# A decoder trunk on eight cores: in the second layer's expert mixer, acts and gates meet on chip instead of through DRAM

## The chip, the cores and the metric

The kernel runs on the 8 cores of one Trainium2 chip, as one program on eight sets of tokens. No core waits for another: each computes its own 128 rows of the output and whatever earlier tokens these need. The metric is the time of one execution in microseconds on the device, which is that of the slowest core; the median of the runs is compared.

## What is computed

Two layers. The first mixes tokens by a short convolution, the second by dilated attention; each then has a mixer of 16,384 experts (PEER), and a gated embedding:

```python
def peer_channel_mixer(h, w_q, sub_keys, u, v):
    q = (hf @ w_q).astype(jnp.float32).reshape(n_tok, PEER_HEADS, 2, PEER_HALF)
    sub = jnp.einsum('thpc,hpkc->thpk', q, sub_keys.astype(jnp.float32))
    top_s, top_i = lax.top_k(sub, PEER_TOPK)
    ...
    gates = jax.nn.softmax(best_s, axis=-1)
    def token_block(args):
        xb, idx, g = args
        act = jnp.einsum('cd,ced->ce', xb, u[idx], preferred_element_type=jnp.float32)
        a = (g * jax.nn.gelu(act, approximate=False)).astype(xb.dtype)
        return jnp.einsum('ce,ced->cd', a, v[idx])
```

An expert is a pair of keys (128 x 128). Per token 8 heads choose 16 experts each. The kernel does not gather rows of `u` and `v`: it computes the acts of all 16,384 experts with dense products, builds a dense table of gates that is zero where no head chose the expert, multiplies the two, and multiplies the result by all of `v`.

## The kernel before

Products are made of two float32r halves (`w_hi`, `w_lo`) and three matmuls each (`three`, L250 to L257). Weights stream in chunks of 128 x 2048 (1 MiB) through five slots `raw`, loaded by SyncE (`load_chunk`, L206). ScalarE rounds a chunk to its high half (`split_hi`, L226), VectorE subtracts to get the low half (`split_lo`, L237), TensorE multiplies. A slot of `raw` is free again once its low half is made.

The change concerns the second layer's mixer, whose tokens are the core's own 128 (`OWN`, `span.by_rows` true). It has two long stretches of 64 chunks each.

`expert_acts` streams `u`. A chunk holds the weights for half of a "four", the acts of four second keys. Every second chunk ScalarE takes the finished four out of PSUM through Gelu into `act_rows` (L849). Two fours later TensorE turns it (`turn_rows`, L1001) into a PSUM bank, ScalarE copies that to a slot of `acts_ring` (L858), and ScalarE's queue stores it to the DRAM tensor `expert_acts` (L820). Beside the first 40 chunks VectorE finds the top 16 of each head (the router). From chunk 40 (`H`) on the gates are built, 8 tokens (a pair of quads) at a time, 16 pairs in 23 steps. VectorE and ScalarE write one-hot rows (`hot_rows`: L973 one instruction and L979 eight; `one_hot`: L869 four and L873 one). TensorE multiplies them into a quad's PSUM bank, four tokens by 128 x 128 (L1035). ScalarE copies each quad to the table `sub`, which holds all 128 x 128 cells of a partition (L884, two for a pair). `hot_rows(j + 1)` waits until pair `j` has been multiplied, since there is room for one pair of one-hot rows.

`expert_sum` streams `v`. SyncE loads the acts back from DRAM into `a_raw` (L1108), 8 keys at a time (512 KiB) and four loads ahead, in its one queue between the chunks of `v`. VectorE multiplies them with the gates (`a_gate`, L1178), ScalarE rounds to `a_hi` (L1150), VectorE makes `a_lo` (L1185), TensorE accumulates into two banks `y`.

Each engine runs its own list of instructions in the order in which its block is written; the loops over `k` set it, and semaphores tie the engines together.

Of the kernel before, what the change touches and what calls it, by code (L numbers as in the profile page):

```python
# [113 lines left out]
class Kernel:  # L114
    def __init__(self, nc, ctx, a):
# [26 lines left out]
        self.acts = {s: nc.dram_tensor(f"expert_acts{s.width}", (NKEY, P, s.width), F32, kind="Internal").ap() for s in (SEEN, OWN)}  # L142
# [394 lines left out]
    def peer(self, layer, span, next_src):  # L537
# [4 lines left out]
        with ExitStack() as kept, ExitStack() as ctx:  # L542
            ring = self.tensor(f"acts_ring{layer}", [P, RING, self.per_store(span) * span.width], ctx=kept)


            sub = self.tensor(f"sub{layer}", [P, NKEY * P if span.by_rows else 2 * NKEY * GT], ctx=kept if span.by_rows else ctx)
# [34 lines left out]
            self.expert_acts(layer, span, h_hi, h_lo, u, sub, v, ring)  # L581
            ctx.close()
            self.expert_sum(layer, span, v, next_src, sub)
# [128 lines left out]
    def expert_acts(self, layer, span, h_hi, h_lo, u_src, sub, v_src, ring):  # L712
# [40 lines left out]
        g_stored = [c(f"gates_stored{r}") for r in range(2)]  # L753

# [3 lines left out]
        acts, gates = self.acts[span], self.gates  # L758
        with ExitStack() as ctx:
# [11 lines left out]
            gt = sub[:].rearrange("p (i t) -> p i t", t=W) if span.by_rows else sub[:].rearrange("p (r i t) -> p r i t", r=2, t=GT)  # L771
# [12 lines left out]
            def quad_gates(q):  # L784
                at = q * QUAD % (W if span.by_rows else GT)
                of_group = gt if span.by_rows else gt[:, q * QUAD // GT % 2]
                return of_group[:, :, at:at + QUAD]

            with self.nc.Block() as block:
                @block.sync  # L790
                def _(sp):
# [3 lines left out]
                    for r in range(RING):  # L795
                        sp.wait_ge(ring_sem[r].sem, ring_sem[r].base + 16 * (len(range(r, stores, RING)) - 1))
# [9 lines left out]
                def _(act):  # L806
# [44 lines left out]
                    def turned_out_rows(k):  # L851
# [23 lines left out]
                    def gates_out(j):  # L875
# [51 lines left out]
                    store_acts(stores - 1)  # L927

                @block.vector
                def _(dve):  # L930
# [51 lines left out]

                    for j in range(pairs_ahead):
# [3 lines left out]
                    for k in range(H, total):  # L987
                        if k > H:
                            low(k + 1 + ahead)
                        for j in pairs_at(k):  # L990
                            hot_rows(j + pairs_ahead)
                    dve.wait_ge(quad_out.sem, quad_out.base + W // QUAD)

                @block.tensor
                def _(pe):
                    def turn_rows(n):
                        pe.wait_ge(rows_ready.sem, rows_ready.base + n + 1)

                        pe.wait_ge(out.sem, out.base + n - 1)
# [24 lines left out]
                    def quads(j):  # L1024
                        if j >= pairs:
                            return
                        for q in quads_of(j):
# [4 lines left out]
                            pe.wait_ge(quad_out.sem, quad_out.base + q + 1 - QBANKS)  # L1032
                            for r in range(QUAD):
# [25 lines left out]
            for s, n in ((done, per_chunk * total), (out, outs * stores),  # L1059
                         *((ring_sem[r], 16 * len(range(r, stores, RING))) for r in range(RING)), (rows_ready, turned_fours), (four_turned, turned_fours),  # L1060
# [7 lines left out]
    def expert_sum(self, layer, span, v_src, next_src, gates_here):  # L1068
# [11 lines left out]
        slots = 4 if span.by_rows else 2  # L1080
        loads = 1 if span.by_rows else 2
# [5 lines left out]
        acts, gates = self.acts[span], self.gates  # L1087
# [823 lines left out]
```

## Time and profile before

| | us |
|---|---|
| median of 3 runs (lowest, highest) | 2174.28 (2170.06, 2177.43) |
| the profiled execution's own time | 2183.64 |
| span of its slowest core, core 4 | 2181.9 |
| spans of the other cores | 2159.0 to 2174.5 |
| busy on core 4: TensorE, VectorE, ScalarE | 1928.7, 1378.5, 1052.7 |

The page is of core 4. A core's span runs from its first instruction to its last; 1.7 us of the execution lie outside the slowest one. On core 4 `expert_acts` of the second layer lies at about 1624 to 1903 us, `expert_sum` at 1910 to 2143 us, and the gated embedding after it up to the end. Times in a timeline are microseconds from the core's own start. The durations of matmuls overlap, since one starts before the one ahead has drained.

### The profile page before, as it was taken

Reading aid. Unit: us, or ns where it says so; the run is one execution under the profiler, and the core shown is the slowest. Engines: PE = TensorE matmul, PEld = TensorE weight load, DVE = VectorE, ACT = ScalarE, POOL = GpSimd, SP = SyncE. Lnnn points to the kernel's source line nnn. Section 1 sums busy time; section 2 is a strip of 40 time slices with the busy share of each in tenths; the row PEclk is TensorE's granted clock in tenths of the full one; section 3 lists DMA queues with packets and bytes.
Section 4 is the critical chain, followed back from the end, with each engine's and each line's share of the span. In section 5 each row is a group of like instructions: output and inputs, shape, how many; then the busy total and the mean of one; then the engine's idle time right before and its main releaser. Section 6 shows DMA issues by size and latency. Waiting matters only on the chain. (4 is left out here: it accounts for less than half of the span.)

```text
span 2181.9 us, 27947 instructions; the slowest of 8 cores (2159.0 to 2181.9 us)
## 1 busy us (share of the span) xinstructions
PE 1928.7 (88%) x11108; PEld 1766.0 (81%) x11108; DVE 1378.5 (63%) x2313; ACT 1052.7 (48%) x1252; POOL 58.3 (3%) x51
## 2 busy tenths in 40 slices
PE   5977999999999968999999978877678889888886
PEld 4976999999999968999999976765456678766664
DVE  2264288998766635555555534458668888777785
ACT  4233443445777633333333333234556569756564
POOL 0000000010000000000000000000200010000000
PEclk9998999999999988999999989988999878888998
DMA  5332355656576677777777512324269887799993
GB/s 193 99 114 97 116 187 189 205 178 194 191 232 239 199 255 248 238 240 242 243 240 241 200 37 104 136 91 170 98 230 311 282 269 236 245 303 312 316 320 135
DMA packets 141569, 445.99 MB, mean 204 GB/s; under 512 B 9600, under 2 KB 97664, under 8 KB 98944
## 3 DMA queue, kind: packets, MB, share of 16 engines
q1 hardware_dynamic: 105696, 393.87, 54.1%
q10 hardware_dynamic: 35744, 50.34, 6.7%
q8 instruction: 88, 1.44, 0.3%
q14 instruction: 41, 0.34, 0.1%
HBM read 393.33 MB, written 50.86 MB: 204 GB/s over the span
## 5 line engine op out<-in xcount | busy, mean ns | idle before, releaser
L237 DVE TENSOR_TENSOR w_lo<-raw,w_hi 128x2048 fp32r<-128x2048 f32 x236 | 573.8, 2433 | 445.8 <-ACT w_hi L226 408.4
L226 ACT ACTIVATE w_hi<-raw 128x2048 fp32r<-128x2048 f32 x236 | 451.4, 1913 | 374.1 <-PE y L257 195.0
L257 PE MATMUL acc_pu<-h_hi_p,w_lo 128*128 128x320 f32 x1024 | 316.3, 309 | 0.0
L255 PE MATMUL y<-a_hi,w_hi 128*128 128x320 f32 x688 | 215.3, 313 | 26.9 <-DVE a_lo L1185 19.5
L255 PE MATMUL acc_pu<-h_hi_p,w_hi 128*128 128x320 f32 x688 | 215.1, 313 | 1.6 <-PEq L592 1.6
L256 PE MATMUL y<-a_lo,w_hi 128*128 128x320 f32 x688 | 214.8, 312 | 0.0
L257 PE MATMUL y<-a_hi,w_lo 128*128 128x320 f32 x688 | 214.7, 312 | 0.0
L256 PE MATMUL acc_pu<-h_lo_p,w_hi 128*128 128x320 f32 x688 | 212.8, 309 | 0.0
L257 PEld LDWEIGHTS acc_pu<-h_hi_p,w_lo 128*128 128x128 f32 x1024 | 192.3, 188 | 0.0
L836 ACT ACTIVATE acts_ring<-acc_pu 128x320 f32<-128x320 f32 x128 | 56.0, 437 | 225.4 <-PE acc_pu L257 220.6
L255 PEld LDWEIGHTS y<-a_hi,w_hi 128*128 128x128 f32 x688 | 131.1, 191 | 27.4 <-issue 19.7
L237 DVE TENSOR_TENSOR w_lo_v<-raw,w_hi_v 128x2048 fp32r<-128x2048 f32 x42 | 96.2, 2290 | 80.6 <-ACT w_hi_v L226 80.6
L226 ACT ACTIVATE w_hi_v<-raw 128x2048 fp32r<-128x2048 f32 x42 | 80.4, 1914 | 112.3 <-PE y L257 92.0
L256 PEld LDWEIGHTS y<-a_lo,w_hi 128*128 128x128 f32 x688 | 131.2, 191 | 0.0
L257 PEld LDWEIGHTS y<-a_hi,w_lo 128*128 128x128 f32 x688 | 131.0, 190 | 0.0
L255 PEld LDWEIGHTS acc_pu<-h_hi_p,w_hi 128*128 128x128 f32 x688 | 129.3, 188 | 2.0 <-issue 1.8
L256 PEld LDWEIGHTS acc_pu<-h_lo_p,w_hi 128*128 128x128 f32 x688 | 129.3, 188 | 0.0
L979 DVE TENSOR_SCALAR hot<-iota,picks_turned 128x128 f32<-128x128 f32 x448 | 119.7, 340 | 0.0
L1035 PE MATMUL quad<-hot 128*128 128x128 f32 x896 | 114.1, 283 | 1.2 <-ACT hot L873 1.2
L1035 PEld LDWEIGHTS quad<-hot 128*128 128x128 f32 x896 | 111.9, 199 | 3.2 <-ACT hot L873 1.9
L255 PE MATMUL acc_pu<-h_hi_p,w_hi_pu 128*128 128x320 f32 x336 | 105.1, 313 | 0.0
L255 PE MATMUL y<-w_hi,a_hi 128*128 128x512 f32 x172 | 74.6, 433 | 34.4 <-DVE w_lo L237 26.1
(348 smaller groups left out, 4133.4 us busy)
## 6 DMA issues: line engine op xcount, KB each, us to landing
raw<-in_peer_u SPq DMA_DIRECT2D x128, 1024.0 KB, 6.9
raw<-in_peer_v SPq DMA_DIRECT2D x128, 1024.0 KB, 12.5
expert_acts<-acts_ring ACTq DMA_DIRECT2D x64, 320.0 KB, 3.8
expert_gates<-sub ACTq DMA_DIRECT2D x10, 2048.0 KB, 9.0
a_raw<-expert_acts SPq DMA_DIRECT2D x15, 1280.0 KB, 7.6
a_gate<-expert_gates SPq DMA_DIRECT2D x15, 1280.0 KB, 13.4
raw<-in_peer_wq SPq DMA_DIRECT2D x16, 1024.0 KB, 6.7
raw<-in_a_w_in SPq DMA_DIRECT2D x12, 1024.0 KB, 6.1
```

The source lines that it names most:

```text
L226: act.activation(self.hi(k), self.raw[:, c % RAW, :], ACT.Copy).then_inc(self.hi_ready, 1)
L237: eng.tensor_tensor(self.lo(k), self.raw[:, c % RAW, :], self.hi(k).bitcast(F32), ALU.subtract).then_inc(self.lo_of[c][0], 1)
L255: pe.matmul(out, lhi, rhi, start=first, stop=False)
L256: pe.matmul(out, lhi, rlo, start=False, stop=False)
L257: return pe.matmul(out, llo, rhi, start=False, stop=last)
L836: act.activation(ring[:, k % RING, b * W:(b + 1) * W], bank[n % 4][:, 0:W], ACT.Gelu).then_inc(out.sem, 1)
L979: placed = dve.tensor_scalar(oh2[:, q % OHS, r, :], self.iota[:], turned[:, 1, t2:t2 + 1], turned[:, 2, t2:t2 + 1], ALU.is_equal, ALU.mult)
L1035: last = pe.matmul(token, oh1[:, q % OHS, r, :], oh2[:, q % OHS, r, :], start=True, stop=True)
```

## The change

A tensor `weighed` of 128 x 128 x 128 (keys by tokens on each partition) takes the place of `acts_ring`, of `expert_acts` in DRAM and of the table of gates, in the second layer only. A cell of it is reached by one four (its acts) and one quad (its gates). Which of the two arrives first is counted out ahead of time (`meetings`). ScalarE copies the cells that nothing has reached yet, VectorE multiplies the others by what stands in PSUM. For each four and each quad the cells are so split into a part for ScalarE and a part for VectorE: the fours 0 to 18 are copied whole, the quads of pair 0 then multiply 76 of their 128 keys and copy 52, those of pair 15 multiply 116 and copy 12, and the fours from 29 on are multiplied whole. `expert_sum` reads `weighed` where it read `a_raw`, with no load and no multiply. The first layer's lists are unchanged.

```diff
-            ring = self.tensor(f"acts_ring{layer}", [P, RING, self.per_store(span) * span.width], ctx=kept)
-            sub = self.tensor(f"sub{layer}", [P, NKEY * P if span.by_rows else 2 * NKEY * GT], ctx=kept if span.by_rows else ctx)
+            ring = None if span.by_rows else self.tensor(f"acts_ring{layer}", [P, RING, self.per_store(span) * span.width], ctx=kept)
+            weighed = self.tensor(f"weighed{layer}", [P, NKEY, P], ctx=kept) if span.by_rows else None
+            sub = self.tensor(f"sub{layer}", [P, PH * 2 * NKEY if span.by_rows else 2 * NKEY * GT], ctx=ctx)
...
+        order, seen = [], {"four": 0, "pair": 0}
+        def leaves(kind, n):
+            order.append((kind, n, seen["pair" if kind == "four" else "four"]))
+            seen[kind] += 1
+        def fours(k):
+            if k % 2 == 0 and k >= 2 * lag:
+                leaves("four", k // 2 - lag)
+        for k in range(H + 1):
+            fours(k)
+        for k in range(H, total):
+            now = pairs_at(k)
+            for j in now[:1]:
+                leaves("pair", j)
+            fours(k + 1)
+            for j in now[1:]:
+                leaves("pair", j)
+        for k in range(total + 2, total + 2 * lag, 2):
+            fours(k)
+        assert seen == {"four": total // 2, "pair": pairs}
+        return order
...
+        four_met, quad_met = c("fours_multiplied"), c("quads_multiplied")
+        there = {} if not span.by_rows else {(kind, n): had for kind, n, had in self.meetings(pairs, pairs_at, H, total, LAG)}
+        tokens_there = lambda n: PAIR * there["four", n]
+        keys_there = lambda q: 4 * there["pair", q // 2]
+        fours_copied = lambda n: sum(tokens_there(m) < P for m in range(n))
+        fours_met = lambda n: sum(tokens_there(m) > 0 for m in range(n))
...
+            def quad_in_psum(q, keys=slice(0, NKEY)):
+                return quad_bank[q % QBANKS][:].rearrange("p (t i) -> p i t", t=QUAD)[:, keys, :]
+            def four_acts(n, tokens):
+                return weighed[:, 4 * n:4 * (n + 1), tokens]
+            def four_in_psum(n, tokens):
+                return bank[2 + n % 2][:].rearrange("p (b t) -> p b t", t=P)[:, :, tokens]
...
                         n = k // 2 - LAG
+                        tokens = slice(tokens_there(n), P)
+                        if tokens.start == P:
+                            return
                         act.wait_ge(four_turned.sem, four_turned.base + n + 1)
-                        ring_free(n)
-                        act.activation(ring[:, n % RING, :], bank[2 + n % 2][:], ACT.Copy).then_inc(out.sem, 1)
-                        store_acts(n - 1)
+                        act.activation(four_acts(n, tokens), four_in_psum(n, tokens), ACT.Copy).then_inc(out.sem, 1)
...
-                            act.activation(quad_gates(q), quad_bank[q % QBANKS][:].rearrange("p (t i) -> p i t", t=QUAD),
-                                           ACT.Copy).then_inc(quad_out.sem, 1)
+                            keys = slice(keys_there(q) if span.by_rows else 0, NKEY)
+                            act.activation(quad_gates(q, keys), quad_in_psum(q, keys), ACT.Copy).then_inc(quad_out.sem, 1)
...
+                    def gates_met(j):
+                        for q in quads_of(j):
+                            keys = slice(0, keys_there(q))
+                            dve.wait_ge(quad_out.sem, quad_out.base + q + 1)
+                            dve.wait_ge(out.sem, out.base + fours_copied(keys.stop // 4))
+                            dve.tensor_tensor(quad_gates(q, keys), quad_gates(q, keys), quad_in_psum(q, keys), ALU.mult).then_inc(quad_met.sem, 1)
+                    def acts_met(k):
+                        if k % 2:
+                            return
+                        n = k // 2 - LAG
+                        tokens = slice(0, tokens_there(n))
+                        if tokens.stop == 0:
+                            return
+                        if tokens.stop < P:
+                            dve.wait_ge(out.sem, out.base + fours_copied(n + 1))
+                        else:
+                            dve.wait_ge(four_turned.sem, four_turned.base + n + 1)
+                        dve.wait_ge(quad_out.sem, quad_out.base + tokens.stop // QUAD)
+                        dve.tensor_tensor(four_acts(n, tokens), four_acts(n, tokens), four_in_psum(n, tokens), ALU.mult).then_inc(four_met.sem, 1)
...
+                        if span.by_rows:
+                            for j in now[:1]:
+                                gates_met(j)
+                            acts_met(k + 1)
+                            for j in now[1:]:
+                                gates_met(j)
+                    for k in range(total + 2, total + 2 * LAG, 2) if span.by_rows else ():
+                        acts_met(k)
...
-                        pe.wait_ge(out.sem, out.base + n - 1)
+                        if n >= 2:
+                            pe.wait_ge(out.sem, out.base + fours_copied(n - 1))
+                            pe.wait_ge(four_met.sem, four_met.base + fours_met(n - 1))
...
+                            if span.by_rows and q >= QBANKS:
+                                pe.wait_ge(quad_met.sem, quad_met.base + q + 1 - QBANKS)
...
+                def whole(h):
+                    g, j = divmod(h, 2)
+                    return weighed[:, h * PER:(h + 1) * PER, :] if span.by_rows else a_raw[:, g % slots, half_of(j), :]
...
-                        for g in range(slots):
+                        for g in range(0 if span.by_rows else slots):
                             load_a(g)
                         for k in range(total):
                             if k + RAW < total:
                                 self.load_chunk(sp, k + RAW, v_src[k + RAW])
-                            if k % PER == 0 and k // PER + slots < G:
+                            if not span.by_rows and k % PER == 0 and k // PER + slots < G:
...
-                            act.activation(a_hi[:, g % 2, half_of(j), :], a_raw[:, g % slots, half_of(j), :], ACT.Copy).then_inc(a_hi_n.sem, 1)
+                            act.activation(a_hi[:, g % 2, half_of(j), :], whole(h), ACT.Copy).then_inc(a_hi_n.sem, 1)
...
-                            if h >= 2 * G:
+                            if h >= 2 * G or span.by_rows:
```


Where the gates are built, VectorE's list around the seventh and eighth pair reads so before. The names: `w_lo` and `w_lo_pu` are slots for low halves, `hot` are one-hot rows.

```order
L237 TENSOR_TENSOR w_lo_pu<-raw,w_hi_pu 128x2048
L973 TENSOR_TENSOR hot<-iota,picks_turned 128x512
L979 TENSOR_SCALAR hot<-iota,picks_turned 128x128 x8
L237 TENSOR_TENSOR w_lo<-raw,w_hi 128x2048
L973 TENSOR_TENSOR hot<-iota,picks_turned 128x512
L979 TENSOR_SCALAR hot<-iota,picks_turned 128x128 x8
L237 TENSOR_TENSOR w_lo<-raw,w_hi 128x2048
```

The same steps of VectorE after the change (a pair's hot rows are now followed by the multiplies of the pair before it, `quad` for gates and `acc_pu` for acts being what is read from PSUM):

```order
L237 TENSOR_TENSOR w_lo_pu<-raw,w_hi_pu 128x2048
L1018 TENSOR_TENSOR hot<-iota,picks_turned 128x512
L1024 TENSOR_SCALAR hot<-iota,picks_turned 128x128 x8
L1034 TENSOR_TENSOR weighed<-weighed,quad 128x88x4 x2
L1049 TENSOR_TENSOR weighed<-weighed,acc_pu 128x4x48
L237 TENSOR_TENSOR w_lo<-raw,w_hi 128x2048
L1018 TENSOR_TENSOR hot<-iota,picks_turned 128x512
L1024 TENSOR_SCALAR hot<-iota,picks_turned 128x128 x8
L1034 TENSOR_TENSOR weighed<-weighed,quad 128x92x4 x2
L237 TENSOR_TENSOR w_lo<-raw,w_hi 128x2048
L1049 TENSOR_TENSOR weighed<-weighed,acc_pu 128x4x56
```

Two quad multiplies stand behind each pair's hot rows and one act multiply behind most second steps; between them and the next hot rows stands a low half, as before.

SyncE's list from the end of `u` through `v` before:

```order
L206 DMA raw<-in_peer_u 128x2048 x59
L206 DMA raw<-in_peer_v 128x2048 x5
L789 UNCONDITIONAL_BRANCH
L1103 UNCONDITIONAL_BRANCH
L1108 DMA a_raw<-expert_acts 128x4x128 x2
L1108 DMA a_raw<-expert_acts 128x8x128 x3
L206 DMA raw<-in_peer_v 128x2048
L1108 DMA a_raw<-expert_acts 128x8x128
L206 DMA raw<-in_peer_v 128x2048 x4
```

and after:

```order
L206 DMA raw<-in_peer_u 128x2048 x59
L206 DMA raw<-in_peer_v 128x2048 x5
L832 UNCONDITIONAL_BRANCH
L1192 UNCONDITIONAL_BRANCH
L206 DMA raw<-in_peer_v 128x2048 x59
L206 DMA raw<-in_ple_wg 128x2048 x4
```

The 17 loads of acts (two of 4 keys, 15 of 8) have left the queue; the last two rows of before, one load and four chunks, went on in that pattern to the end of the loads. In VectorE's list of that stretch the 32 multiplies (L1178) are gone and nothing is put in their place:

```order
L1270 TENSOR_TENSOR a_lo<-weighed,a_hi 128x512 x2
L237 TENSOR_TENSOR w_lo<-raw,w_hi 128x2048
L237 TENSOR_TENSOR w_lo_v<-raw,w_hi_v 128x2048
L237 TENSOR_TENSOR w_lo<-raw,w_hi 128x2048
L1270 TENSOR_TENSOR a_lo<-weighed,a_hi 128x512
```

where before it began:

```order
L1178 TENSOR_TENSOR a_raw<-a_raw,sub 128x512
L1185 TENSOR_TENSOR a_lo<-a_raw,a_hi 128x512
L1178 TENSOR_TENSOR a_raw<-a_raw,sub 128x512
L1185 TENSOR_TENSOR a_lo<-a_raw,a_hi 128x512
L1178 TENSOR_TENSOR a_raw<-a_raw,sub 128x512
L237 TENSOR_TENSOR w_lo<-raw,w_hi 128x2048
```

Three multiplies no longer stand ahead of the first low half of the stretch.

## Rows read from the trace of the kernel before

**Rows 1.** The page, busy time by engine on core 4.
```profile
PE 1928.7 (88%) x11108; PEld 1766.0 (81%) x11108; DVE 1378.5 (63%) x2313; ACT 1052.7 (48%) x1252; POOL 58.3 (3%) x51
```

**Rows 2.** Span and granted clock of two cores.
```profile
core 3: 2174.5 us, clock 0.939
core 4: 2181.9 us, clock 0.937
```

**Rows 3.** Busy time by window, core 4: gates being built, then `expert_sum`.
```profile
core 4: us, PE busy (x) PEld busy (x) DVE busy (x) ACT busy (x) POOL busy (x), PEclk, DMA share, GB/s
1792.00:1898.00 106.00, 105.63 (x558) 93.73 (x558) 93.25 (x166) 94.51 (x155) 0.00 (x0) 0.84 0.76 241
1910.00:2143.00 233.00, 199.15 (x768) 152.80 (x768) 182.64 (x128) 139.49 (x95) 0.00 (x0) 0.93 0.94 316
```

**Rows 4.** The same view of core 3 while its gates are built.
```profile
core 3: us, PE busy (x) PEld busy (x) DVE busy (x) ACT busy (x) POOL busy (x), PEclk, DMA share, GB/s
1803.00:1895.00 92.00, 91.17 (x545) 79.46 (x544) 88.72 (x158) 90.21 (x147) 0.00 (x0) 1.00 0.83 269
```

**Rows 5.** Tile `quad`, first and last start: core 3, then core 4.
```profile
L1035 PE MATMUL quad<-hot x256: 270/275/347, 1802.9 to 1895.4; 128*128 128x128 f32 x128
L1035 PE MATMUL quad<-hot x256: 271/308/419, 1793.7 to 1897.3; 128*128 128x128 f32 x128
```

**Rows 6.** Tile `y`, first and last start: core 3, then core 4.
```profile
L255 PE MATMUL y<-w_hi,a_hi x172: 392/396/792, 1908.9 to 2134.1; 128*128 128x512 f32 x172
L255 PE MATMUL y<-w_hi,a_hi x172: 392/396/796, 1910.3 to 2142.0; 128*128 128x512 f32 x172
```

**Rows 7.** Group of instructions while gates are built, core 4.
```profile
L884 ACT ACTIVATE sub<-quad 128x512 f32<-128x512 f32 x32 | 17.2, 586 | 0.9 <-PE quad L1035 0.9
```

**Rows 8.** Timeline of core 3, VectorE from one low half to the next.
```profile
1851.88 2.29 DVE L237 TENSOR_TENSOR w_lo<-raw,w_hi 128x2048 fp32r<-128x2048 f32 x1
...
1854.09 0.68 DVE L973 TENSOR_TENSOR hot<-iota,picks_turned 128x512 f32<-128x512 f32 x1
...
1854.69 2.14 DVE L979 TENSOR_SCALAR hot<-iota,picks_turned 128x128 f32<-128x128 f32 x8
...
1856.96 2.29 DVE L237 TENSOR_TENSOR w_lo<-raw,w_hi 128x2048 fp32r<-128x2048 f32 x1
```

**Rows 9.** Group on core 4: VectorE with one operand in PSUM.
```profile
L1204 DVE TENSOR_TENSOR x_own<-x_own,y 128x512 f32<-128x512 f32 x2 | 1.3, 682 | 0.7 <-PE y L257 0.7
```

**Rows 10.** Timeline of core 4 from the last turned four to the first `y`.
```profile
1901.48 0.66 PE L1001 MATMUL acc_pu<-ident,act_rows 128*128 128x128 f32 x4 [0.25 <-ACT act_rows L849]
1902.80 0.60 ACT L858 ACTIVATE acts_ring<-acc_pu 128x512 f32<-128x512 f32 x1 [0.88 <-DMA expert_acts<-acts_ring]
...
1904.21 5.37 SPq L1108 DMA_DIRECT2D a_raw<-expert_acts  x5
1908.07 0.69 DVE L1178 TENSOR_TENSOR a_raw<-a_raw,sub 128x512 f32<-128x512 f32 x1 [9.55 <-DMA a_raw<-expert_acts]
...
1909.45 0.69 DVE L1185 TENSOR_TENSOR a_lo<-a_raw,a_hi 128x512 fp32r<-128x512 f32 x1 [0.69 <-ACT a_hi L1150]
...
1910.29 0.77 PE L255 MATMUL y<-w_hi,a_hi 128*128 128x512 f32 x1 [8.15 <-DVE a_lo L1185]
```

**Rows 11.** Waits of core 4, 1900 to 2140 us.
```profile
ACT w_hi L226 <- DMA raw<-in_peer_v: 50.2, 27, 6.4
```

**Rows 12.** Timelines of core 4: SyncE's last load of acts, two chunks on ScalarE.
```profile
2079.11 0.38 SPq L1108 DMA_DIRECT2D a_raw<-expert_acts  x1
...
2090.32 1.91 ACT L226 ACTIVATE w_hi<-raw 128x2048 fp32r<-128x2048 f32 x1
...
2137.91 1.92 ACT L226 ACTIVATE w_hi<-raw 128x2048 fp32r<-128x2048 f32 x1 [0.53 <-DMA raw<-in_ple_wg]
```

**Rows 13.** Busy time by window near the end of `expert_sum`: core 4, then core 7.
```profile
2100.00:2115.00 15.00, 14.04 (x58) 10.25 (x58) 13.48 (x10) 10.79 (x7) 0.00 (x0) 1.00 1.00 335
2100.00:2115.00 15.00, 14.64 (x63) 11.22 (x62) 14.39 (x9) 11.23 (x8) 0.00 (x0) 1.00 0.99 349
```

More of the change, by code:

```diff
@@ L580, in peer @@
                 self.sub_scores(qT, keys, keys_sem, sub, layer, span)
-            self.expert_acts(layer, span, h_hi, h_lo, u, sub, v, ring)
+            self.expert_acts(layer, span, h_hi, h_lo, u, sub, v, ring, weighed)
             ctx.close()
-            self.expert_sum(layer, span, v, next_src, sub)
+            self.expert_sum(layer, span, v, next_src, weighed)
     def sub_scores(self, qT, keys, keys_sem, sub, layer, span):
@@ L710, in per_store, with meetings, expert_acts @@
         return 4 if span.by_rows else 2
-    def expert_acts(self, layer, span, h_hi, h_lo, u_src, sub, v_src, ring):
+    def meetings(self, pairs, pairs_at, H, total, lag):
+        order, seen = [], {"four": 0, "pair": 0}
[18 more added lines that the diff above has]
+        return order
+    def expert_acts(self, layer, span, h_hi, h_lo, u_src, sub, v_src, ring, weighed):
         c = self.counter
@@ L757, in expert_acts @@
         OHS = 2 * pairs_ahead
-        acts, gates = self.acts[span], self.gates
+        acts, gates = self.acts, self.gates
         with ExitStack() as ctx:
@@ L793, in _ @@
                         self.load_chunk(sp, k + RAW, u_src[k + RAW] if k + RAW < total else v_src[k + RAW - total])
-                    for r in range(RING):
+                    for r in range(0 if span.by_rows else RING):
                         sp.wait_ge(ring_sem[r].sem, ring_sem[r].base + 16 * (len(range(r, stores, RING)) - 1))
@@ L926, in _ @@
                         turned_out_rows(k)
-                    store_acts(stores - 1)
+                    if not span.by_rows:
+                        store_acts(stores - 1)
                 @block.vector
@@ L1058, in expert_acts @@
             turned_fours = fours if span.by_rows else 0
[L1059 to L1060 removed]
+            for s, n in ((done, per_chunk * total), (out, fours_copied(fours) if span.by_rows else outs * stores),
+                         *((ring_sem[r], 0 if span.by_rows else 16 * len(range(r, stores, RING))) for r in range(RING)),
+                         (four_met, fours_met(fours) if span.by_rows else 0), (quad_met, nq if span.by_rows else 0), (rows_ready, turned_fours), (four_turned, turned_fours),
                          (routed, 1), (exped, 1), (gated, 1), (turned_n, 3), (turned_out, 3),
@@ L1066, in expert_acts, with expert_sum @@
             self.end()
-    def expert_sum(self, layer, span, v_src, next_src, gates_here):
+    def expert_sum(self, layer, span, v_src, next_src, weighed):
         c = self.counter
@@ L1078, in expert_sum @@
         done, a_n, a_hi_n, a_lo_n = (c(n) for n in ("ys_done", "a_gated", "a_hi_ready", "a_lo_ready"))
-        slots = 4 if span.by_rows else 2
-        loads = 1 if span.by_rows else 2
+        slots = 2
+        loads = 0 if span.by_rows else 2
         a_in = [c(f"a_in{r}") for r in range(slots)]
@@ L1086, in expert_sum @@
         last_stored = G - -(-RING * self.per_store(span) // SET)
-        acts, gates = self.acts[span], self.gates
+        acts, gates = self.acts, self.gates
         with ExitStack() as ctx:
@@ L1091, in expert_sum @@
                 self.begin(total, next_src is not None, ctx2, f"v{layer}", (3, 3))
-                a_raw = self.tensor(f"a_raw{layer}", [P, slots, SET, W], ctx=ctx2)
+                a_raw = None if span.by_rows else self.tensor(f"a_raw{layer}", [P, slots, SET, W], ctx=ctx2)
                 if not span.by_rows:
@@ L1225, in _ @@
                             last.then_inc(done.sem, 1)
-            for s, n in ((done, total), (first_in, 16 * loads), (a_n, 2 * G), (a_hi_n, 2 * G), (a_lo_n, 2 * G), *((r, 16 * loads * G // slots) for r in a_in)):
+            for s, n in ((done, total), (first_in, 16 * loads), (a_n, 0 if span.by_rows else 2 * G), (a_hi_n, 2 * G), (a_lo_n, 2 * G), *((r, 16 * loads * G // slots) for r in a_in)):
                 s.base += n
```

34 lines of the change are left out of this document (17 added, 17 removed).

## The prediction, made before the changed kernel was timed

> **What bounds the kernel now.** I read the page first: TensorE is busy for 1928.7 of 2181.9 us [rows 1], but that is a mean over stages with different limits, so the two stretches that the change touches are read by window and by core. The profiled execution took 2183.64 us, its slowest core's span is 2181.9 and 1.7 lie around it; the median of the runs is 2174.28, and what I sum up for the spans I take off the median as it stands.
>
> The first stretch builds the gates beside the last 23 chunks of `u`. It comes in two kinds. On core 4 it lasts from 1793.7 to 1897.3, 103.6 us, and on core 3 from 1802.9 to 1895.4, 92.5 us [rows 5]. Core 4's granted TensorE clock there is 0.84, and TensorE is busy 105.63 of 106 us while VectorE does 93.25 and ScalarE 94.51: TensorE sets the end [rows 3]. Core 3's clock is 1.00, and VectorE is busy 88.72 and ScalarE 90.21 of 92 [rows 4]: these two set it, beside a TensorE that is just keeping up. The reader is to see that VectorE has 12.8 us to spare on core 4 and 3.3 on core 3. In its timeline core 3's VectorE has no gap from one low half to the next: 1851.88 to 1856.96, that is 5.08 us for a low half and one pair's hot rows [rows 8].
>
> The second stretch, `expert_sum`, runs from the first `y` to the last: 231.7 us on core 4, 225.2 on core 3 [rows 6]. No compute engine is full (TensorE 199, VectorE 183, ScalarE 139 of 233) but the DMA engines are, 0.94 at 316 GB/s [rows 3]. ScalarE waits 50.2 us for chunks of `v` in one group of rows alone [rows 11]. That is 67.1 MB of `v` and 8.4 MB of acts through one queue. Where no acts are left to load (the last such load is issued at 2079.11) 15 chunks go from 2090.32 to 2137.91, 3.17 us each [rows 12], at 335 to 349 GB/s with the DMA engines at 1.00 [rows 13]. Over the whole stretch it is (231.7 - 5.1) / 63 = 3.60 us a chunk, where 5.1 is what lies outside the first and last low-half rounding (from 2137.91 to the last `y` at 2142.0, and 1.0 at the start).
>
> Between them lies a handover through DRAM: the last four is turned by 1902.14, its copy ends at 1903.40, SyncE issues the load at 1904.21, VectorE multiplies at 1908.07 and the first `y` comes at 1910.29 [rows 10], 8.15 us with TensorE idle.
>
> **Part 1, VectorE gets the multiplies where it is fullest.** 16,384 cells of a partition are multiplied either way. Before, that was 32 instructions in `expert_sum`. Now it is 45 instructions, all beside the gates: 32 for quads (304 to 464 cells each) and 13 for fours. Ahead of the last quad product lie 30 and 10 of them, 11,328 + 2,592 = 13,920 cells. A cell's price: 2048 in 2.29 us and 512 in 0.68 [rows 8] give 1.05 ns a cell and 0.15 us on top of an instruction; back to back, 512 cells take 0.60 from start to start, 0.07 on top. With one operand in PSUM 512 cells take 682 ns [rows 9], the same. So 13,920 x 1.05 = 14.6, and 40 x 0.07 to 0.15 = 2.8 to 6.0, together 17.4 to 20.6; I take 19. On core 3 nothing hides it: 92.5 + 19 = 111.5. If all of its 3.3 idle microseconds were used the growth is 14, and if each of the 15 pairs met a new wait of 0.4 us (two thirds of a 512-cell instruction) it is 25.
>
> The new waits: VectorE now waits for ScalarE's copy of the quad and of the four. Behind that wait stand the next low half, and TensorE behind it. I expect it mostly met already, since VectorE first does the next hot rows, 0.60 + 2.27 = 2.87 us [rows 8], after the products of the pair, while ScalarE needs from there one 512-cell instruction and two copies, which are now shorter than the 586 ns of a full one [rows 7]. ScalarE is relieved: a quad's copy falls from 512 cells to between 208 and 48. TensorE waits for a quad's bank two pairs later and for a four's bank two fours later, which is further off than VectorE's own delay.
>
> With VectorE the bound, TensorE's clock no longer matters here: a step of low half, hot rows and multiplies is 5.08 + about 1.2 = 6.3 us. So core 4 also ends at about 111.5, which for it is only +7.9.
>
> **Part 2, the handover.** After the last turned four VectorE multiplies it (0.69 and some 0.05 to start), the engines cross into the next block (1903.40 to 1904.21, 0.81), ScalarE rounds 512 cells (0.66 with its start) and VectorE's subtraction to TensorE takes 0.84 [rows 10]: 3.05 in place of 8.15, so -5.1. VectorE's leftovers of the last pair (1.2 us) and of four 29 (0.7) hide behind TensorE's last chunk. Were they not hidden, 2 us would be lost.
>
> **Part 3, `expert_sum`.** The loads of acts leave the queue, with 32 multiplies on VectorE that had slack here. What is late next is the chunk itself. I take 3.1 us a chunk, just under the 3.17 of the rows without acts, since five chunks are staged at the start and VectorE no longer has its multiply (it was busy 13.48 to 14.39 of 15 us in that window [rows 13]). 63 x 3.1 + 5.1 = 200.4: core 4 -31.3, core 3 -24.8. Upper end 3.2, if the clock of that window (1.00) falls to the stretch's mean of 0.93 and TensorE's 14.04 of 15 grow with it: +6. Lower end 3.17 x 14.04 / 15 = 2.97, TensorE without a gap: -8.
>
> The Trainium skill, HBM Reference, section Specifications (TRN2), gives each core of a pair about 358 GB/s when both stream; by that figure a chunk of 1.05 MB takes 2.93 us and the sum would come out 11 us lower. The trace's 349 GB/s stays below it, and I go by the trace.
>
> **Part 4, edits with one answer.** 32 stores of 256 KiB leave ScalarE's queue. No instruction that waits for `u` is held up by transfers in my rows, so I count nothing; the order listing shows the loads gone, so that the change does not do what it says is excluded. The first layer is the same.
>
> **The sum.** Core 3: 2174.5 [rows 2] + 19 - 5.1 - 24.8 = 2163.6. Core 4: 2181.9 + 7.9 - 5.1 - 31.3 = 2153.4. The slowest core changes: cores whose clock was full while gates were built gain least. From 2181.9 to 2163.6 is -18.3. Off the median, 2174.3 - 18.3 = 2156; in a run whose slowest core was already of core 3's kind the gain is only 10.9, so I say **2157**.
>
> **The rivals.** (a) VectorE pays for the quads' shape. A quad is read with 512 bytes between neighbours in PSUM and met in `weighed` in runs of four cells, and no VectorE row of before does that. For it speaks no measured row. Against it: ScalarE copies a quad in that very shape in 586 ns [rows 7] and a contiguous four in 600 [rows 10]. If VectorE took double time for a cell of a quad, 11,328 x 1.05 = +11.9: 2169. The Trainium skill, SBUF — State Buffer, section Door 1: The DMA port swizzle, says that SBUF has lines of 16 bytes and PSUM of 8, and that each access that crosses to a new line pays; by that rule the quad multiplies would be the dear ones. ScalarE's rows do not bear it out.
>
> (b) Better: `v` streams at TensorE's pace of 2.97 us, -8, and VectorE's added work half fits its gaps, -3: 2146.
>
> (c) Slower: `v` does not speed up. Then what holds a chunk at 3.60 us is not the acts in the queue but the turnaround of the five slots of `raw` (a slot comes free only with its low half, and is then loaded again). Core 3: 2174.5 + 19 - 5.1 = 2188.4, core 4 2184.7; against the slowest core that is +6.5, against a median run whose slowest core was like core 3 +13.9. I put it at 2184. It turns the sign on core 3 from (225.2 - 13.9 - 5.1) / 63 = 3.27 us a chunk on. Against it speak the 15 chunks at 3.17 with the same five slots [rows 12]; for it, that other cores may then have been past their peak, though core 7 shows 349 GB/s in the same window as core 4 its 335 [rows 13].
>
> **How the numbers follow.** Forecast 0.62 (its own range 2147 to 2167), rival (a) 0.17, (b) 0.13, (c) 0.08. A difference of 0.3%, 6.5 us, is about what a measurement of this kernel can tell from no change. Faster holds the forecast, (b) and a third of (a), the part where a cell costs half again and not double: 0.81. Within 0.3%: the rest of (a), 0.11. Slower: 0.08. The range: the bounds of the forecast for the slowest core are +6 +6 and -5 -8, but seldom all at once; down to (b) and a little below, up past (a): 2144 to 2172.
>
> **What would show it.** Multiplies of quads at (cells x 1.05 + 150) ns. First to last quad product 108 to 117 us on every core, whatever its clock, with VectorE at 95% or more and TensorE idle between steps. `y` starting 3 us after the last turned four. No wait for acts; 3.0 to 3.2 us a chunk of `v`, DMA share near 1.00. I am wrong if quad multiplies take 0.9 us or more, if ScalarE's copies make VectorE wait for over 6 us in all, if the gates stretch passes 120 us, or if a chunk of `v` takes more than 3.27 us.

## The result, and the profile after

The changed kernel takes 2139.7 us, median of 4 runs (lowest 2136.75, highest 2222.87), beside 2172.2 for the kernel before in the same session. The ratio is 0.985, 95% interval 0.983 to 0.988. One of the four executions, 2222.87, fell in a state in which the cores of one die run longer at a lower clock, so the ratio, and the comparisons of times below, use undisturbed executions alone. The kernel is faster by some 32 us where 15 to 18 were forecast, and 2139.7 lies below the forecast range of 2144 to 2172.

Spans of four cores, to be read against [rows 2] (all eight lie between 2124.0 and 2135.0; before, between 2159.0 and 2181.9):

```profile
core 0: 2131.8 us, clock 0.958
...
core 3: 2124.0 us, clock 0.959
core 4: 2133.5 us, clock 0.953
...
core 7: 2135.0 us, clock 0.956
```

The page after (core 7; compare [rows 1]) has less TensorE time and the same VectorE time, since the multiplies only moved:

```profile
span 2135.0 us, 27916 instructions; the slowest of 8 cores (2124.0 to 2135.0 us)
...
PE 1904.4 (89%) x11108; PEld 1739.3 (81%) x11108; DVE 1377.2 (65%) x2326; ACT 1040.8 (49%) x1249; POOL 58.3 (3%) x51
...
DMA packets 108016, 429.20 MB, mean 201 GB/s; under 512 B 8816, under 2 KB 64112, under 8 KB 65392
```

The last line read on the page before:

```profile
DMA packets 141569, 445.99 MB, mean 204 GB/s; under 512 B 9600, under 2 KB 97664, under 8 KB 98944
```

16.8 MB less, half of it stores and half loads, and 33,553 packets less. 32,768 of these are of 512 bytes or more and under 2 KB, and 32,768 pieces of 512 bytes are just the 16.8 MB.

**The gates stretch.** Tile `quad`, first and last start, core 3 and then core 4 (compare [rows 5]), then the windows of core 4 and core 7 (columns as in [rows 3]):

```profile
L1119 PE MATMUL quad<-hot x256: 270/275/348, 1781.4 to 1885.0; 128*128 128x128 f32 x128
```
```profile
L1119 PE MATMUL quad<-hot x256: 270/275/377, 1789.2 to 1893.2; 128*128 128x128 f32 x128
```
```profile
1790.00:1894.00 104.00, 95.97 (x550) 80.46 (x549) 104.00 (x198) 81.67 (x148) 0.00 (x0) 1.00 0.63 217
```
```profile
1790.00:1894.00 104.00, 95.80 (x546) 80.32 (x545) 103.78 (x201) 82.61 (x149) 0.00 (x0) 1.00 0.60 214
```

Every core now takes 103.6 to 104.0 us. VectorE is busy all the time, TensorE is not, ScalarE has 22 us to spare, and the granted clock is 1.00 everywhere. Core 3, at full clock before, grew by 11.1 (from 92.5), core 4 by 0.4 (from 103.6, at 0.84).

VectorE's steps on core 7 (compare [rows 8]; between these lines nothing of VectorE is left out):

```profile
1844.87 2.33 DVE L237 TENSOR_TENSOR w_lo<-raw,w_hi 128x2048 fp32r<-128x2048 f32 x1
1847.07 0.73 DVE L1018 TENSOR_TENSOR hot<-iota,picks_turned 128x512 f32<-128x512 f32 x1
1847.68 2.19 DVE L1024 TENSOR_SCALAR hot<-iota,picks_turned 128x128 f32<-128x128 f32 x8
1849.73 1.06 DVE L1034 TENSOR_TENSOR weighed<-weighed,quad 128x384 f32<-128x384 f32 x2
1850.66 0.49 DVE L1049 TENSOR_TENSOR weighed<-weighed,acc_pu 128x288 f32<-128x288 f32 x1
1851.02 2.33 DVE L237 TENSOR_TENSOR w_lo<-raw,w_hi 128x2048 fp32r<-128x2048 f32 x1
```

The column of starts says more than that of durations. From low half to hot rows it is 2.20 us, hot rows to multiply 2.66, two multiplies of 384 cells 0.93, one of 288 cells 0.36. From start to start a multiply so costs cells / 0.96 ns and 0.065 us on top, and low half with hot rows 4.86 where [rows 8] have 5.08. The group of the four quads of 384 cells:

```profile
L1034 DVE TENSOR_TENSOR weighed<-weighed,quad 128x384 f32<-128x384 f32 x4 | 2.1, 592 | 0.0
```

**The handover**, the three engines of core 7 (compare [rows 10]):

```profile
1898.99 0.66 PE L1083 MATMUL acc_pu<-ident,act_rows 128*128 128x128 f32 x4 [0.25 <-ACT act_rows L892]
1899.68 0.69 DVE L1049 TENSOR_TENSOR weighed<-weighed,acc_pu 128x512 f32<-128x512 f32 x1 [0.22 <-PE acc_pu L1083]
...
1900.95 1.15 ACT L1239 ACTIVATE a_hi<-weighed 128x512 fp32r<-128x512 f32 x2 [2.01 <-PEq L832]
1901.61 1.29 DVE L1270 TENSOR_TENSOR a_lo<-weighed,a_hi 128x512 fp32r<-128x512 f32 x2 [1.24 <-ACT a_hi L1239]
...
1902.45 0.47 PE L255 MATMUL y<-w_hi,a_hi 128*128 128x512 f32 x1 [2.80 <-DVE a_lo L1270]
```

TensorE waits 2.80 us where it waited 8.15. No DMA stands in the chain any more.

**`expert_sum`.** Tile `y`, core 3 and then core 4 (compare [rows 6]), and the windows of core 4, the whole stretch and 15 us of it (compare [rows 3] and [rows 13]):

```profile
L255 PE MATMUL y<-w_hi,a_hi x172: 387/396/628, 1892.7 to 2084.2; 128*128 128x512 f32 x172
```
```profile
L255 PE MATMUL y<-w_hi,a_hi x172: 393/396/632, 1900.8 to 2094.1; 128*128 128x512 f32 x172
```
```profile
1903.00:2094.00 191.00, 185.33 (x760) 139.42 (x759) 161.71 (x94) 135.53 (x93) 0.00 (x0) 1.00 0.98 335
2040.00:2055.00 15.00, 14.49 (x60) 10.77 (x60) 12.60 (x8) 10.11 (x8) 0.00 (x0) 1.00 0.99 346
```

191.5 us on core 3, 193.3 on core 4 (before 225.2 and 231.7). By the prediction's formula, (stretch - 5.1) / 63, that is 2.96 to 3.00 us a chunk on the eight cores, at 334 to 339 GB/s, and it holds from end to end. ScalarE still waits for the chunks, but never long (core 7; us in all, times, longest; compare [rows 11]):

```profile
ACT w_hi L226 <- DMA raw<-in_peer_v: 31.2, 34, 1.9
```

Added up, as means of the eight cores in us:

| | before | after | difference |
|---|---|---|---|
| start to first turned four | 1640.3 | 1636.7 | -3.6 |
| to the first quad product | 152.5 | 150.8 | -1.7 |
| first to last quad product | 98.7 | 103.7 | +5.0 |
| last quad product to first `y` | 12.7 | 7.7 | -5.0 |
| first to last `y` | 226.6 | 192.9 | -33.7 |
| last `y` to the end | 39.7 | 39.4 | -0.3 |
| span | 2170.4 | 2131.2 | -39.2 |

### The profile page after: what moved, and what is told of

It is laid out like the page before. It is cut to its first block and busy times, and to the rows that moved or that the text cites. A ratio compares the mean times of both kernels' runs of the same rounds, so it can differ in the third digit from the quotient of the medians.

```text
span 2135.0 us, 27916 instructions; the slowest of 8 cores (2124.0 to 2135.0 us)
## 1 busy us (share of the span) xinstructions
PE 1904.4 (89%) x11108; PEld 1739.3 (81%) x11108; DVE 1377.2 (65%) x2326; ACT 1040.8 (49%) x1249; POOL 58.3 (3%) x51
## 5 line engine op out<-in xcount | busy, mean ns | idle before, releaser
L1119 PEld LDWEIGHTS quad<-hot 128*128 128x128 f32 x896 | 106.9, 191 | 12.5 <-issue 10.2
L257 PE MATMUL y<-a_hi,w_lo_v 128*128 128x320 f32 x336 | 103.9, 309 | 0.0
```

Of the source, the lines that this page charges most:

```text
L257: return pe.matmul(out, llo, rhi, start=False, stop=last)
L1119: last = pe.matmul(token, oh1[:, q % OHS, r, :], oh2[:, q % OHS, r, :], start=True, stop=True)
```

## The experiments

Each profile is read by the same stretches. A ratio is that to the kernel before, run in the same session; experiments 2, 3 and 9 are read from their profiled executions alone.

**1. The bytes back in the queue.** The changed kernel, with the loads that the change took away, now idle:

```diff
+ idle_acts = self.tensor(f"idle_acts{layer}", [P, 4, SET, W], ctx=ctx2) if span.by_rows else None
...
+ sp.dma_start(idle_acts[:, r], acts[g * SET:(g + 1) * SET, :, 0:W].rearrange("i p t -> p i t")).then_inc(idle_in[r].sem, 16)
```

> The changed kernel, with as many bytes loaded back in expert_sum of the second layer as before (16 loads of 8 keys by 128 tokens, 512 KiB each, from the first layer's acts in DRAM, in the places of SyncE's list where the loads of acts stood), into a buffer that nobody reads. Theory A (the bytes in SyncE's queue set the pace of expert_sum): a chunk of v goes from 2.97 back to about 3.6 us, the stretch from the first to the last y from 193 to 225 to 232 us, the total from 2139.7 to about 2172. Rival B (what was slow before were VectorE's 32 multiplies and the waits on either side of them): the stretch stays at 193 us, the total at 2140 to 2143.

Measured: ratio to the kernel before 1.001 (0.995 to 1.006), so the whole gain is gone. The `y` stretch is 221.7 to 228.2 us on the eight cores, 3.44 to 3.54 a chunk; core 0:

```profile
1898.00:2125.00 227.00, 195.42 (x765) 147.18 (x766) 164.05 (x96) 138.13 (x95) 0.00 (x0) 0.95 0.98 324
```

The gates stretch stays at 103.6 to 103.9. VectorE has no multiplies here and the acts are on chip, so the loads alone cost the 33 us. They are 16 of 512 KiB, 2.06 us each, where a chunk of v, twice the size, takes 2.98: byte for byte they cost 1.4 times as much (1.7 times by experiment 2, where twelve loads are worth 30.3 us). They are made of pieces of 512 bytes, but no run changed the size of the pieces, so that this is the reason is not shown.

**2. The loads taken out of the kernel before.** Only the first four groups of acts are loaded; the other twelve groups are multiplied from stale slots.

```diff
- if k % PER == 0 and k // PER + slots < G:
+ if not span.by_rows and k % PER == 0 and k // PER + slots < G:
...
```

> The kernel before, with only the first four groups of acts loaded back in the second layer (the slots are then multiplied again; the output is not the reference's): the other 12 loads are left out, every multiply is kept. Theory A: the stretch of y falls from 225 to 232 us to 193 to 197, the total to 2140 to 2147. Rival B: it stays, total 2172.

Measured: 195.0 to 197.1 us, 3.01 to 3.05 a chunk, with the 32 multiplies still there; core 0:

```profile
1888.00:2084.00 196.00, 188.10 (x762) 141.77 (x763) 180.52 (x127) 140.32 (x95) 0.00 (x0) 0.98 1.00 335
```

Both directions agree: the twelve loads are 30 of the 33.7 us. The gates stretch, whose code is that of the kernel before, is 92.5 to 92.8 on all eight cores at a clock of 1.00 (one at 0.99), and so it is in experiment 3. So the four throttled cores of the profile before were that execution's.

**3. The multiplies taken out of the kernel before**, its loads kept:

```diff
+ if span.by_rows:
+     dve.sem_inc(a_n.sem, 1)
+     return
```

> The kernel before, with VectorE's 32 multiplies of acts and gates in expert_sum of the second layer left out (the waits and the signals stay; the gates have no effect there, so the output is not the reference's). Theory A: VectorE had slack, the total stays within 0.3% of 2172. Rival B: 20 to 30 us less, 2142 to 2152.

Measured: 223.1 to 228.2 us, 3.46 to 3.54 a chunk; core 0:

```profile
1894.00:2119.00 225.00, 193.47 (x762) 149.22 (x763) 162.35 (x96) 138.26 (x95) 0.00 (x0) 0.93 0.96 322
```

VectorE does 20 us less (182.64 in [rows 3]) and nothing moves. Its multiplies were free where they stood.

**4. The multiplies taken out of the changed kernel**, all 45 (`dve.sem_inc` in their place).

> The changed kernel, with VectorE's 45 multiplies beside the gates left out (waits and signals stay, so the cells keep only what came first). Theory A (the gates stretch is now VectorE's work and nothing else): from the first to the last quad product 92 us on cores with a full clock in place of 103.6, and 103 to 106 on cores whose granted clock falls to 0.81 there because TensorE is then the one that never waits; total 2129 to 2140. Rival C (the new waits on ScalarE's copies set it, not the work): still about 103.6 us on all cores at a clock of 1.00, total 2140.

Measured: ratio 0.984 (0.975 to 0.992), not to be told from the changed kernel's 0.985. Six cores show 91.9 to 92.2 us for the gates, core 4 103.9 and core 5 101.8; core 0, then core 4:

```profile
1790.00:1882.00 92.00, 91.58 (x548) 79.92 (x547) 88.75 (x159) 81.66 (x148) 0.00 (x0) 1.00 0.71 249
```
```profile
1796.00:1899.00 103.00, 102.58 (x543) 90.88 (x542) 89.84 (x157) 81.07 (x146) 0.00 (x0) 0.84 0.61 220
```

So the multiplies are worth 11.6 us on a core at full clock, and VectorE's work is all of the growth. On the throttled core 4 they are worth nothing (103.9 without them, 104.0 with them), and it is the slowest core of this execution, 2139.8 us, where the changed kernel's slowest has 2135.0. What the multiplies cost in the time of the kernel the interval, 18 us either way, cannot tell. Core 0 shows one thing more. TensorE is busy 91.58 of 92 us at full clock, with VectorE at 88.75 and ScalarE at 81.66: it is TensorE that ends this stretch at 92.

**5. Two of three products.** The changed kernel with a third of `expert_sum`'s matmuls left out:

```diff
- last = self.three(pe, bank[half][:], a_hi[:, g % 2, j, :], a_lo[:, g % 2, j, :], hi[:, w], lo[:, w], ...)
+ pe.matmul(bank[half][:], a_hi[:, g % 2, j, :], hi[:, w], start=k + b == 0, stop=False)
+ last = pe.matmul(bank[half][:], a_hi[:, g % 2, j, :], lo[:, w], start=False, ...)
```

> The changed kernel, in which the second layer's expert_sum forms only two of the three products of a chunk (the product of the acts' low halves with the weights' high halves is left out, so y is less exact). After's y stretch takes 191.5 to 194.2 us on the eight cores, 2.96 to 3.00 us a chunk, with DMA engines at 0.98 and TensorE busy 186 of 193 us; both are nearly full. Theory A, a chunk goes at the pace of its bytes (1.05 MB at 334 to 350 GB/s): with a third of TensorE's work gone the pace stays at 2.93 to 3.00 us and the y stretch at 188 to 194 us, TensorE busy about 125. Rival C, TensorE's 12 matmuls a chunk set it: the pace falls by up to a third, to VectorE's 2.3 to 2.5 us a chunk, and the stretch to 150 to 165 us, with some 30 us off the kernel's time.

Measured: 191.0 to 195.3 us, 2.95 to 3.02 a chunk; ratio 0.985 (0.981 to 0.989). Core 0:

```profile
1900.00:2093.00 193.00, 136.53 (x506) 91.66 (x505) 161.10 (x93) 136.56 (x94) 0.00 (x0) 0.98 0.98 333
```

TensorE has almost 50 us less to do and the stretch does not shrink. Its 97% in the changed kernel did not make it the bound.

**6. Half the bytes.** Each load of a chunk of `v` brings 1024 of 2048 columns:

```diff
...
- sp.dma_start(self.raw[:, slot, :], src).then_inc(self.raw_landed[slot], 16)
+ sp.dma_start(self.raw[:, slot, 0:columns], src[:, 0:columns]).then_inc(self.raw_landed[slot], 16)
```

> The changed kernel, in which each load of a chunk of v in the second layer brings only the first 1024 of its 2048 columns; all of the computation runs on (on stale columns, so y is not the reference's). Theory A (bytes): with half the bytes the DMA engines are no longer full, and the pace falls from 2.96 to 3.00 us to the next bound. That is TensorE: 186.3 us busy of 63 to 64 chunks is 2.91 a chunk by its busy time, which holds stalls on its own pipeline, so a fall to between 2.76 and 2.91, y stretch 177 to 186 us, 6 to 15 us off the kernel. Rival C (TensorE sets the pace already): pace and time unchanged within 1 us over the stretch. Together with the run without a product this tells whether one of the two resources alone holds the chunk or both are level.

Measured: 179.2 to 179.3 us on all eight cores, 2.76 a chunk; ratio 0.981 (0.975 to 0.987). Core 0:

```profile
1901.00:2079.00 178.00, 178.00 (x762) 143.72 (x761) 161.71 (x94) 137.18 (x94) 0.00 (x0) 0.99 0.63 196
```

Here TensorE is the bound: no gap, 12 matmuls of 0.23 us. With experiment 5 it gives the order of the limits of a chunk: bytes 2.98, TensorE 2.76, then the rest. No further saving on TensorE or VectorE helps in this stretch, and one on bytes at most 14 us.

**7. A candidate to beat both: GpSimd makes four low halves** (chunks 44, 48, 52 and 56 of `u`) in the gates stretch, where it is idle and VectorE full.

```diff
+ lent = (44, 48, 52, 56) if span.by_rows else ()
+ self.begin(total, True, ctx, f"pu{layer}", slots, lent)
...
+ for k in lent:
+     self.split_lo(pool, k, (done, per_chunk))
...
+ if k <= total and k not in lent:
```

> A candidate that should beat both: the changed kernel, in which GpSimd, idle in that stretch, makes the low halves of four chunks of u (44, 48, 52, 56) of the second layer in place of VectorE. After's gates stretch is VectorE's (103.8 of 104 us busy, 2.20 us a low half). Theory: four low halves taken off VectorE are 8.8 us, so on cores at a clock of 1.00 the stretch falls from 104 to about 95 us, the next bound being TensorE (95.8 of 104 busy in after). Where the granted clock falls to 0.84 once TensorE is full, as the run without multiplies showed on two cores, the stretch stays at 104, so that the slowest core gains less: between 0 and 9 us off the kernel, 2 to 6 most likely. Rival: GpSimd takes much longer than four chunks for one low half, or shares VectorE's port, so that VectorE's instructions there grow: the stretch stays at 104 or grows.

Measured: ratio 0.992 (0.989 to 0.996), slower than the changed kernel by 0.7%. The gates stretch grew to 114.9 to 115.2. GpSimd, then VectorE of core 0:

```profile
1806.81 4.63 POOL L237 TENSOR_TENSOR w_lo<-raw,w_hi 128x2048 fp32r<-128x2048 f32 x1 [15.92 <-ACT w_hi L226]
```
```profile
1805.13 6.40 DVE L1027 TENSOR_SCALAR hot<-iota,picks_turned 128x128 f32<-128x128 f32 x8
...
1814.32 2.14 DVE L1027 TENSOR_SCALAR hot<-iota,picks_turned 128x128 f32<-128x128 f32 x8
```

The same eight hot rows take 2.14 us alone and 6.40 beside GpSimd's subtraction: VectorE stands for 4.3 of GpSimd's 4.6 us. A low half lent saves 2.2 and costs 4.3. For four that is 8.4 of the 11.3 us by which the stretch grew; the rest is waits, as the 1.36 us of VectorE's wait for TensorE behind the first of these rows. The Trainium skill, SBUF — State Buffer, section Who interferes with whom, says that one pair of ports is shared by VectorE and GpSimd, and that where a VectorE instruction uses it too, whichever issues first holds it for its whole instruction while the other is blocked. The 4.3 us of standstill beside a subtraction of 4.63 agree.

**8. Four slots of `raw` in place of five** (`RAW = 4`), for rival (c).

> The changed kernel with four slots of raw in place of five, everywhere. This is the forecast's rival (c): if the turnaround of the slots (load, rounding, low half, next load) held a chunk back, a slot less makes it dearer, and the pace of v goes from 2.98 us to 2.98 x 5/4 = 3.7 us and the y stretch to 235. If the bytes hold it, the loads in flight only have to cover the latency of one: with a landing of some 10 us for 1 MB against 3.0 us a chunk, four slots are just short, so that 2.98 to 3.2 us a chunk are possible; unchanged pace means that the slots are no bound at all. The rest of the kernel (u and the projections) may lose a few us in either case.

Measured: 195.1 to 199.7 us, 3.02 to 3.09 a chunk, mean 197.7 against 192.9; ratio 0.986 (0.982 to 0.990). A slot less costs 4.8 us of 193, where a bound by turnaround would have cost 47 (a quarter of 2.98 us for each of 63 chunks). So the turnaround does not set the pace. That four slots cost anything suggests that five only just cover the time of the loads; six were not tried.

**9. A second dose on VectorE.** Ahead of each multiply of a quad stands an idle one of the same size, up to 400 cells, whose product nobody reads:

```diff
...
+ idle = self.iota[:, twice].unsqueeze(2).to_broadcast([P, twice.stop, QUAD])
+ dve.tensor_tensor(again[:, q % 4, twice, :], idle, quad_in_psum(q, twice), ALU.mult)
```

> The changed kernel with a second, idle multiply ahead of every multiply of a quad: the quad's product in PSUM times a constant, up to 400 cells of it, into a scratch tile that nobody reads. Ahead of the last quad product lie 30 of these with 10,976 cells. It is for the one step of the forecast that missed in the gates stretch: the multiplies there cost 11.1 us and not 19. After's own steps (384 cells twice 0.93 us apart, 288 cells 0.36) give 1 / 0.96 ns a cell and 0.065 us on top, together 17.1 us for the 13,920 cells and 40 instructions, of which some 6 would have gone into what VectorE waited and started late before. Theory D (full price, slack used up): a second dose meets no slack and costs 10.976 / 0.96 + 30 x 0.065 = 13.4 us in full, first to last quad product 103.7 + 13.4 = 117.1 us, between 116 and 118.5, at a granted clock of 1.00 on every core. Rival E (a multiply is simply cheaper than its row says, for it overlaps with its neighbours): the dose costs 10.976 / 13.920 x 11.1 = 8.8 us, 112.5. Everything after it as in the changed kernel: 2.4 us to the first y, 2.95 to 3.04 us a chunk of v.

Measured: 115.7 us on all eight cores, +12.0, between the two theories and nearer D. Core 0:

```profile
1847.36 0.53 DVE L1038 TENSOR_TENSOR again<-iota,quad 128x384 bf16<-128x384 f32 x1
1847.83 0.54 DVE L1039 TENSOR_TENSOR weighed<-weighed,quad 128x384 f32<-128x384 f32 x1
1848.29 0.53 DVE L1038 TENSOR_TENSOR again<-iota,quad 128x384 bf16<-128x384 f32 x1
1848.76 0.54 DVE L1039 TENSOR_TENSOR weighed<-weighed,quad 128x384 f32<-128x384 f32 x1
```

A dose starts 0.46 to 0.47 after the last: 384 / 0.96 ns + 0.065. What was miscounted is how many lie ahead of the end. The timeline shows the last pair's hot rows ahead of the multiplies of the last pair but one, so the last quad product waits for 28 quads and not 30. 28 doses with 10,176 cells are 10.6 + 1.8 = 12.4 us, 0.4 above the measured. The other four fall behind the last quad product: from there to the first `y` it is 9.9 us and not 7.7, which was expected to stay. The granted clock was 0.97 to 0.99 here and not 1.00, as D had it.

## Why the prediction was wrong, step by step

**The bounds of before** were read rightly for `expert_sum` (bytes) and for the gates on a throttled core (TensorE). For the gates on a core at full clock I named VectorE and ScalarE, beside a TensorE that is "just keeping up", and that step failed. TensorE sat idle there once. Its idle time ahead of quad products (us in all, times, longest), core 3 before from 1803 to 1893 us and core 7 after from 1790 to 1894 us:

```profile
PE quad L1035 <- issue: 0.8, 1, 0.8
```
```profile
PE quad L1119 <- issue: 7.1, 8, 1.4
```

Experiment 4 agrees: with ScalarE's 90.21 us down to 81.66 the stretch still takes 92.0, and TensorE is busy for 91.58 of it. VectorE was not the bound but had slack, in its 3.3 idle microseconds and, unseen, in its starts. I read [rows 8] as a VectorE without a gap. But a low half with its hot rows takes 5.08 us there and 4.86 in a VectorE that never waits, for the second low half of these rows, at 1856.96, started only when ScalarE had rounded its chunk, at 1854.93 + 1.93 (core 3 before):

```profile
1854.93 1.93 ACT L226 ACTIVATE w_hi<-raw 128x2048 fp32r<-128x2048 f32 x1
```

**Part 1, +19, was too dear by 7.9.** "On core 3 nothing hides it" is where it failed. The work itself is 16.0 us. The instructions ahead of the end are 28 quads and 10 fours, 12,992 cells, and not 40 with 13,920. A cell costs 1.04 ns and an instruction 0.065 us, the lower end of what I gave (the 0.07 read from back-to-back rows): 13.5 + 2.5 = 16.0. By the new end of 103.6 VectorE's list without the multiplies takes 103.6 - 16.0 = 87.6 us, 4.9 less than the 92.5 that the stretch took before. So 4.9 of the 16.0 met slack and 11.1 showed. I had the 3.3 idle microseconds as the lower bound only. Of the 7.9, 4.9 are this slack, 1.9 the price (19 against 17.1 at 0.96 and 0.065) and 1.1 the count. Experiment 9, a dose that finds no slack, is paid nearly in full. The new waits that I priced at up to 0.4 us a pair did not show: VectorE is busy 103.78 of 104.

**"So core 4 also ends at about 111.5, +7.9"** was +0.4, the same end of the stretch misjudged. That a VectorE-bound stretch takes the same time on all cores was right.

**Part 2, 3.05 us, measured 2.80.** Right to a quarter of a microsecond.

**Part 3, 3.1 us a chunk, measured 2.96 to 3.00, missed by as much:** 7.5 us as the mean of the cores, 8.9 on core 3. My middle value was held up by the 3.17 of [rows 12], from a window in which core 4 loaded no acts; why that window was slower than the changed kernel is not settled, though other cores may still have been loading theirs. My lower end was 2.97, and its reason, "TensorE without a gap", was wrong: experiment 6 shows 2.76 for that, experiment 5 that TensorE does not set the pace. By the figure of 358 GB/s in the Trainium skill, HBM Reference, section Specifications (TRN2), a chunk was estimated at 2.93 us; the trace's 2.96 to 3.00 is nearer to that than to the 3.1 that I took from the window.

**Part 4, counted 0.** Right: experiment 3, with the stores of before, shows 150.8 to 151.7 us to the first quad product, like the changed kernel's. The 1.7 us of the table are that one execution's.

**The sum took the wrong core.** I read core 3 as the slowest, at 2163.6. But 2174.5 held a late start: its first turned four was at 1652.2 where the mean is 1640.3, in code that the change doesn't touch, and experiment 3, the same code again, has 1630.0 to 1645.5 with other cores late. That is chance and not a kind of core. Against core 4's own sum of 2153.4 the measured 2133.5 is 19.9 less: 7.5 from the gates, 7.1 from the chunks, 0.3 from the handover, and 5.0 from stretches that the change leaves alone (start 2.8, to the first quad 1.7, end 0.5).

**The rivals.** (a) falls: quads of 384 cells, read with 512 bytes between neighbours, take 592 ns, which is 1.04 a cell and 0.19 on top, no more than a four (642 ns for one of 416 cells, 635 for a quad of 416). The Trainium skill's rule on lines, in SBUF — State Buffer, section Door 1: The DMA port swizzle, would have made these dear; the row does not show it. (c) falls: with the same five slots `v` did speed up, and experiment 8 says the same. (b), 2146, named the pace, though not its reason, and kept core 3's late start and 16 us for the gates.

**What throttling did.** I had taken the four throttled cores as a fixed kind. 32 cores were profiled without multiplies in the gates stretch (the kernel before, experiments 2, 3 and 4), each with TensorE busy to within 1% of it. The clock was 0.81 to 0.87 there on 6 of them, 0.97 to 0.99 on 3 and 1.00 on 23. It was 1.00 on all of 40 with VectorE as the bound (the changed kernel, experiments 1, 5, 6 and 8), where TensorE was busy 95.8 of 104. But with VectorE as the bound and TensorE less busy still (98 to 99 of 115.7, 100 to 104 of 115) it was 0.97 to 0.99 on the eight cores of experiment 9, and 0.94 on six and 0.87 on two of experiment 7. So the gaps in TensorE alone do not keep the clock up, and what makes it fall is open. A throttled TensorE needs 101.8 to 105.7 us, about what VectorE needs now, so on just the cores that are throttled the added work costs next to nothing.

## What to carry to other kernels

Where a stretch is bound by DMA, price a transfer that leaves the queue by what it cost there, from the difference of two stretches, and not by its bytes: here the loads cost 1.4 to 1.7 times their bytes, and the whole of it came back. Before you add work to an engine, find out which engine ends the stretch: one that is nearly full need not be it. The work costs its starts, not its durations, less the time by which the engine's own list is shorter than the stretch, and only those instructions count that stand ahead of the one that ends it: read these off the order. And take the slowest core's time apart before you sum on it; what comes from code that the change doesn't touch is not its own.

## What the runs showed that I had not expected

- Loads in pieces of 512 bytes cost 2.06 us per 512 KiB in a full queue (experiment 1; 2.5 by experiment 2), against 1.49 for as much of a chunk of `v`.
- GpSimd's subtraction stops VectorE for 4.3 of its 4.6 us (experiment 7).
- TensorE at 97% busy had 7% of hidden slack: 2.98 against 2.76 us a chunk (experiments 5 and 6).
- The gates stretch shrank by 11.6 us on six cores when its multiplies were left out, and yet the slowest core of that execution was no faster, since it was one of two that were throttled (experiment 4).
